# A relative-position bias table spread to 128 rows in DRAM by one transfer from SBUF instead of two through DRAM

**Profiler page.** One profiled execution on the slowest core, in us unless ns is written; L12 is line 12 of the kernel. 1 busy time (PEld: TensorE's weight loads), 2 busy tenths in 40 slices (PEclk: granted clock), 3 DMA queues, 4 the chain that ended last, 5 costly groups with the idle time before them and its releaser, 6 DMA issues.

```text
span 1174.4 us, 13836 instructions
## 1 busy us (share of the span) xinstructions
PE 1163.5 (99%) x5434; PEld 963.9 (82%) x5434; DVE 666.5 (57%) x823; ACT 447.5 (38%) x681; POOL 474.6 (40%) x268
## 2 busy tenths in 40 slices
PE   8999999999999999999999999999999999999998
PEld 6888887898888888888888888778988888888886
DVE  3684247155655556577456835834465535656673
ACT  5212246453222222275553333644422322225642
POOL 4744442636445445200467443023645444530004
PEclk9999999999999999999999999999999999999999
DMA  7787502336767223366663342012567632225663
GB/s 276 264 270 263 197 19 72 109 108 241 267 238 236 91 93 104 98 188 193 198 263 126 108 151 101 19 55 73 197 236 247 232 108 89 93 95 156 195 195 118
DMA packets 63283, 187.33 MB, mean 160 GB/s; under 512 B 5075, under 2 KB 5331, under 8 KB 62848
## 3 DMA queue, kind: packets, MB, share of 16 engines
q1 hardware_dynamic: 59320, 173.38, 44.2%
q10 hardware_dynamic: 3912, 13.27, 3.4%
HBM read 161.44 MB, written 26.50 MB: 160 GB/s over the span
## 4 chain that ended last, share of the span: by engine, by line
PE 99%; DMA 0%; DVE 0%; ACT 0%; DVEq 0%; POOLq 0%; issue 0%; POOL 0%
PE ps L1328 30%; PE ps L1330 30%; PE ps L1329 30%; PE ps L1593 2%; PE ps L1559 2%; PE ps L1365 1%; PE ps L1577 1%; PE ps L1605 0%; DMA ident<-ident_in 0%; PE ps L1695 0%; PE ps L1673 0%; PE ps L1557 0%; PE ps L1698 0%; PE ps L1685 0%; PE ps L1556 0%; PE ps L1711 0%
## 5 line engine op out<-in xcount | busy, mean ns | idle before, releaser
L392 POOL TENSOR_TENSOR w_lo<-w_raw,w_hi 128x1024 fp32r<-128x1024 f32 (+1 forms) x179 | 433.3, 2432 | 613.6 <-ACT w_hi L518 611.9
L1328 PE MATMUL ps<-h_hi,w_hi 128*128 128x512 f32 (+1 forms) x1008 | 383.4, 380 | 0.0
L1330 PE MATMUL ps<-h_hi,w_lo 128*128 128x512 f32 (+1 forms) x1008 | 382.0, 379 | 0.0
L1329 PE MATMUL ps<-h_lo,w_hi 128*128 128x512 f32 (+1 forms) x1008 | 382.0, 379 | 0.0
L518 ACT ACTIVATE w_hi<-w_raw 128x1024 fp32r<-128x1024 f32 x240 | 244.9, 1031 | 304.1 <-DMA w_raw<-weights 229.7
L1328 PEld LDWEIGHTS ps<-h_hi,w_hi 128*128 128x128 f32 x1008 | 189.6, 188 | 35.9 <-issue 0.5
L1329 PEld LDWEIGHTS ps<-h_lo,w_hi 128*128 128x128 f32 x1008 | 189.6, 188 | 35.6 <-issue 0.2
L1330 PEld LDWEIGHTS ps<-h_hi,w_lo 128*128 128x128 f32 x1008 | 189.6, 188 | 35.6
L1036 DVE TENSOR_TENSOR prod<-work,ps 128x512 f32<-128x512 f32 x44 | 30.3, 688 | 194.7 <-ACT work L685 194.7
L685 ACT ACTIVATE work<-ps 128x512 f32<-128x512 f32 x44 | 26.3, 598 | 252.8 <-PE ps L1330 252.8
L1330 PE MATMUL ps<-w_hi,prod_r 128*128 128x512 f32 x308 | 119.8, 389 | 0.0
(11 more groups left out here) (152 smaller groups left out, 1228.2 us busy)
## 6 DMA issues: line engine op xcount, KB each, us to landing
w_raw<-weights SPq DMA_DIRECT2D x156, 512.0 KB, 3.3
stage<-fold_w SPq DMA_DIRECT2D x22, 1024.0 KB, 6.4
fold_t<-stage SPq DMA_DIRECT2D x22, 1024.0 KB, 5.0
w_raw<-fold_t SPq DMA_DIRECT2D x40, 512.0 KB, 4.3
w_raw<-fold_w SPq DMA_DIRECT2D x30, 512.0 KB, 4.1
x<-x_in SPq DMA_DIRECT2D x4, 512.0 KB, 6.4
gain_post<-norms ACTq DMA_DIRECT2D x4, 512.0 KB, 3.9
w_raw<-fold_t SPq DMA_DIRECT2D x8, 256.0 KB, 3.1
```

Of the source, the lines that this page charges most:

```text
L392: nc.gpsimd.tensor_tensor(w_lo[:, c % RING, 0:n], w_raw[:, c % RING, 0:n], w_hi[:, c % RING, 0:n].bitcast(F32), ALU.subtract).then_inc(lo_ ...
L1328: mm(to, held[0], moved[0], start=start, stop=False, skip_group_check=more)
L1329: mm(to, held[0], moved[1], start=False, stop=False, skip_group_check=more)
L1330: return mm(to, held[1], moved[0], start=False, stop=stop, skip_group_check=more)
```

**Old kernel.**

| | before |
|---|---|
| time, median of 3 | 1176.15 us (1175.92 to 1176.21) |
| profiled execution: time | 1176.21 us |
| profiled execution: span | 1174.4 us |
| TensorE matmul busy | 1163.5 us, 99% |
| VectorE busy | 666.5 us, 57% |
| GpSimd busy | 474.6 us, 40% |
| ScalarE busy | 447.5 us, 38% |
| DMA, mean over the span | 160 GB/s |
| granted TensorE clock | 0.999 |

**Reference program.**

```python
def t5_bucket(rel):
    n = jnp.maximum(rel, 0)
    ...
    return jnp.where(n < max_exact, n, large)

def moba_attention(q, k, v, rel_bias, pos):
    ...
    bias_t = rel_bias.astype(jnp.float32).T
        ...
        s_own = jnp.einsum('bhqd,bhld->bhql', qi, k_own) * scale + bias_t[:, t5_bucket(rel_own)]
        s_own = jnp.where(rel_own >= 0, s_own, NEG)
        p = jax.nn.softmax(jnp.concatenate([s_sel, s_own], axis=-1), axis=-1)
    ...

def reference(x, rel_bias, ...):
    for layer in range(DEPTH):
        hn = rms_norm(x, norm_mix_pre[layer])
        if layer % 2 == 0:
            m = even_mixer(hn, even_w_in[i], even_gn[i], even_w_out[i], rel_bias, pos)
        else:
            m = odd_mixer(hn, odd_w_in[i], odd_b_forget[i], odd_w_out[i])
        x = x + rms_norm(m, norm_mix_post[layer])
        hn = rms_norm(x, norm_ffn_pre[layer])
        x = x + rms_norm(swiglu(hn, ffn_w_in[layer], ffn_w_out[layer]), norm_ffn_post[layer])
    return x
```

**Change tried.** The transfer to `bias_once` and the copy in DRAM become one transfer, from the four partitions of `bias_row` straight to the 128 rows of each head, with a step of zero over the rows on the source side. `bias_rows` is laid out with the head outermost instead of the row outermost, and the load of `rel` follows with other steps; it reads the same bytes to the same places. ScalarE issues two transfers instead of three; the wait and the semaphore of the middle one go, and the load of `rel` is still issued after the rounding of chunk 19 (`RG0` is 20).

```diff
-    bias_once = nc.dram_tensor("bias_once", [MOBA, DIFFS], F32, kind="Internal")
-    bias_rows = nc.dram_tensor("bias_rows", [P, MOBA, DIFFS], F32, kind="Internal")
+    bias_rows = nc.dram_tensor("bias_rows", [MOBA, P, DIFFS], F32, kind="Internal")
...
             highs(AHEAD, 12)
             act.wait_ge(rel_copied, 1)
 
-            act.dma_start(bias_once.ap(), bias_row[0:MOBA, :]).then_inc(rel_stored, 16)
-            highs(12, 16)
+            act.dma_start(bias_rows.ap(), bias_row[0:MOBA, :].unsqueeze(1).to_broadcast([MOBA, P, DIFFS])).then_inc(rel_stored, 16)
+            highs(12, RG0)
 
             act.wait_ge(rel_stored, 16)
-            act.dma_start(bias_rows.ap(), bias_once.ap().partition_broadcast(P)).then_inc(rel_spread, 16)
-            highs(16, RG0)
-
-            act.wait_ge(rel_spread, 16)
-            act.dma_start(rel[:], bass.AP(bias_rows, P - 1, [[MOBA * DIFFS - 1, P], [DIFFS, MOBA], [1, SEQ]])).then_inc(rel_landed, 16)
+            act.dma_start(rel[:], bass.AP(bias_rows, P - 1, [[DIFFS - 1, P], [P * DIFFS, MOBA], [1, SEQ]])).then_inc(rel_landed, 16)
             highs(RG0, OUT0 + 3)
```

More of the change, by code:

```diff
@@ L264, in build @@
         moba_v_done, moba_v_read = sem("moba_v_done"), sem("moba_v_read")
-        rel_rows_done, rel_copied, rel_stored, rel_spread, rel_landed = (
-            sem(n) for n in ("rel_rows_done", "rel_copied", "rel_stored", "rel_spread", "rel_landed"))
+        rel_rows_done, rel_copied, rel_stored, rel_landed = (
+            sem(n) for n in ("rel_rows_done", "rel_copied", "rel_stored", "rel_landed"))
         forget_logit, forget_log, f_ready, f_stored, f_landed = (
```

**Predicted.** The prediction took TensorE to bound the kernel, with 99% of the chain of waits. 0 removed from the path plus 0 added gave 1176.1 us, expected between 1175.0 and 1177.6, with chance 0.92 of staying within 0.2%.

**Outcome.** Change in run time: +1.4%.

| | before | after |
|---|---|---|
| time, median | 1176.11 us (1175.92 to 1176.21, 4 runs) | 1194.99 us (1186.22 to 1196.22, 4 runs) |
| ratio after / before, 95% interval | | 1.0145 (1.0097 to 1.0194) |
| span of the profiled execution | 1174.4 us | 1193.9 us |
| TensorE matmul busy | 1163.5 us | 1167.4 us |
| mean granted TensorE clock | 0.999 | 0.992 |

The kernel became slower by 1.0% to 1.9%. The profiled execution of after took 1195.71 us.

A forecast was written before the change was run, and what follows sets the result against it.

The forecast's parts named there:

- the size of the store: New 1280 KB store from four partitions: estimated at twice the old copy, 20 us, delaying no matmul, so 0 added.
- the way to the slower side: Reading only four partitions takes 50 us or more, blocks weight chunks; TensorE stands some 10 us, about 1186 us; slower 0.06.
- about 24 us of margin for weight chunk 16: Weight stream: chunk 16 rounded at 73.78 us, used at 102.7 us; less rounding and low part, about 24 us left.
- the same ring depth ahead of them: Weight stream: the new store competes with chunks 12 and 13, at unchanged ring depth, and still delays no matmul.
- the step removed was off the path: ScalarE's queue: removing the 10 KB store and replacing the DRAM copy takes 0 from the path, which is 99% TensorE.
- the slack of 83 us: Load of rel: there at about 90 us, first read by VectorE at 172.8 us, some 83 us of slack.

**Why the prediction of no change was wrong.**

**Main cause.** The new store writes each head's row of biases 128 times from SBUF to DRAM; it reads one 2560-byte row 128 times from each of SBUF partitions 0, 1, 2 and 3, and these four together gave only 22 GB/s. The store of 1280 KB thus took from 43 to about 103 us, held four of the 16 DMA engines meanwhile, and made everything else on them late: the weight chunks (512 KB each; one took 40.4 us to land) and the folded parts of the second FFN weight (1 MB each). With the four rows in partitions 0, 36, 72 and 108 and nothing else about the store changed, its packets took 112 ns instead of 336 ns, and the kernel 1176.00 us instead of 1194.99 us.

**The step that failed: the size of the store.** The prediction took it for twice the old copy within DRAM, 20 us from 10.3 us, and so put the added time at 0. It took about 60 us, and TensorE stood 14.9 us more. The doubling had no row behind it: no transfer in the trace of before read a few SBUF partitions many times over. The prediction did name a slow read of four partitions, 50 us or more and about 1186 us, as the way to the slower side, and gave slower a chance of 0.06. The mechanism was that one; its chance was too low and its price too small.

**Not the number of engines.** It looks as if the outermost size of 4 did the harm: DMA busy share was 0.25 during the store. Two runs part these. With the copy made within DRAM and split in the same four, the kernel took 1175.84 us and a packet 101 ns. With the store from SBUF dealt to all engines as four transfers, the engines were 89% busy, the store still moved 26 GB/s, a packet took 1197 ns, and the kernel 1193.78 us. More engines at a narrow source only put more engines into the queue. It ran on four engines in the changed kernel: busy share 0.25 of 16. The page "DMA: Bandwidth & Descriptors" of the Trainium skill, section "Rules for kernel authors", says that an outermost size below 16 confines a transfer to that many engines at most. The share of 0.25 agrees.

**What is shared.** The limit belongs to the group of partitions 0 to 3 and not to one partition: four of them at once gave 22 GB/s, and transfers of one partition each 26 GB/s. Rows 32 apart gave 43 GB/s, with packets of 165 ns, and rows 36 apart 51 GB/s, with packets of 112 ns. The changed kernel shows it within one store, too: from 98 to 103 us, when its packets filled less than one engine's time (4.1% of 16), they took 126 ns instead of the 336 ns of 60 to 75 us, from the same four partitions. The page "SBUF — State Buffer" of the Trainium skill, section "Door 1: The DMA port swizzle", puts partitions 0 to 3 on one port, 0 and 32 on one, 64 and 96 on another, and 0, 36, 72 and 108 on four, with some 27 GB/s for a port. Packets of 336, 165 and 112 ns for one, two and four ports agree with it, the last being near the 101 ns of the copy from DRAM on as many engines; so do the 26 GB/s of the transfers from one partition each.

**How the store held the others.** From 60 to 75 us SyncE's queue got 129 packets through beside the store's 128, and they took 123 ns each. The even count suggests that the two queues took turns on the four engines; no row here splits the packets by engine, so it is not shown. If it is so, a weight packet on those four engines came every 336 + 123 = 459 ns, about a quarter of its own pace (an estimate from these two times), and the kernel uses a weight chunk only once all of it has landed.

**Not the moment of issue.** With the same store issued at 61.8 us instead of 43.1 us the kernel took 1191.84 us, 3 us less than the changed kernel.

**The margin was read from one consumer.** The prediction held about 24 us of margin for weight chunk 16 against the store, and of chunks 12 and 13 said only that they had the same ring depth ahead of them. With a store of 60 us two things were nearer. Chunk 13, fetched 5 us after the store's issue, was rounded at 88.37 us and cost TensorE 6.0 us. And the folded weight parts had no margin in the sum at all: SyncE's queue and VectorE both work in order, so a slow 1 MB store (44.75 us, 39.58 us long) held the next load (18.66 us), that held VectorE, and that held the evacuation which TensorE needs. 5.7 us lie between VectorE's taking the load and TensorE's start (103.03 to 108.72 us); for a start at 91.81 us, as before, the store and the load together had to be done in 91.81 - 5.69 - 44.75 = 41.4 us, and they took 58.2 us, 16.9 us more. TensorE stood for it 8.9 us. With VectorE's fold step moved behind the evacuations the kernel took 1188.18 us.

**Where the 19.5 us of span lie.** The two new waits are 14.9 us. After each, TensorE ran 11 matmuls at the lower clock:

```profile
91.99:96.40 4.41, 4.41 (x11) 3.44 (x12) 0.00 (x0) 1.06 (x1) 2.38 (x1) 0.50 0.70 206
96.40:99.70 3.30, 3.30 (x15) 2.48 (x13) 0.00 (x0) 0.00 (x0) 0.00 (x0) 0.99 0.62 184
...
108.72:113.30 4.58, 4.58 (x11) 3.61 (x12) 4.48 (x6) 1.81 (x2) 3.75 (x2) 0.50 0.96 309
```

The eighth column is the granted clock, 0.50, the lower level of 1.2 GHz, which followed the idle stretches; matmuls start every 0.43 us there and every 0.227 us at 2.4 GHz. 2 x 11 x 0.2 us is 4.4 us; 14.9 + 4.4 = 19.3 of the 19.5 us.

**What held.** TensorE does bound the kernel, the step removed was off the path, and the reader of rel (the shifted bias table that is loaded from the 128 rows) never waited, though the load of rel moved from 84.5 to 118.08 us: the slack of 83 us was real. The loss came through the shared DMA engines and the in-order queues behind them. One of the four timed runs of the changed kernel took 1186.22 us; which of the two waits was shorter in it is open, as there is no trace of it.

**What to carry to other kernels.**

Size a transfer by its narrowest end: how many bytes leave how many SBUF partitions, and how far apart those lie, before how many engines share it. To multiply a few rows, store them once and copy within DRAM, or keep the rows in partitions that lie well apart (36 here). When a slow transfer enters a busy stretch, list every later transfer on the shared engines and every in-order queue behind it, and take the smallest margin.

**What was not expected of the hardware.**

- Four neighbouring SBUF partitions gave 22 GB/s on 4 engines and a single one 26 GB/s on all engines, while the same core moved 397 GB/s at other times.
- A transfer that is slow at its source slows other queues on its engines: a 512 KB weight chunk that came in 3.3 us (median over the kernel before) took 40.4 us beside it.
- Spreading the narrow transfer over more engines did not help the others: chunk 13 was then rounded at 97.11 us instead of 88.37 us.
